# A decoder block's kernel: the order of its tail and of its first expert turns changed, and a flag read earlier

### What is the reference?

```python
h = h + jnp.concatenate([attn, conv], axis=-1) @ w_out[i]
y = moe(rms_norm(h, g_ffn[i]).reshape(B * S, D), w_router[i], b_router[i],
        w_up[i], b_up[i], w_down[i], b_down[i])
h = h + y.reshape(B, S, D)
gate = jax.nn.sigmoid((rms_norm(h, g_ple[i]) @ w_ple_gate[i]).astype(jnp.float32))
h = h + ((p[i] @ w_ple_proj[i]).astype(jnp.float32) * gate).astype(h.dtype)
...
return rms_norm(h, g_final)
# an expert:
h = x[toks] @ w_up[e] + b_up[e]
gt, lin = jnp.split(h, 2, axis=-1)
gt = jnp.minimum(gt, SWIGLU_LIMIT)
lin = jnp.clip(lin, -SWIGLU_LIMIT, SWIGLU_LIMIT)
act = gt * jax.nn.sigmoid(SWIGLU_ALPHA * gt) * (lin + 1.0)
return act @ w_down[e] + b_down[e]
```

### What does the change do?

- The flag is read by each engine at the start of the first pass (by SP after its first turn's issues) and not behind the pass.
- The first expert's splits are issued on ScalarE ahead of the softmax's exponential, its first low part on VectorE ahead of the bias adds; the first two chunks of the second turn are split within the first turn.
- The last expert's transposes stand on PE inside the down product of the expert before; its own down product writes banks 0 and 1; the transposes of `p` stand inside it; the projection follows directly.
- `y_rows` is loaded by slot: the first two results of each row once expert 29 is scattered, the third after expert 30, the fourth after expert 31, into buffers of their own.
- The gain `g_ple` is multiplied into the gate's weights as they are split, and the norm's factor is the scale of the sigmoid, so `z` is the transposed `h` itself. 
- The last tile's gate product, sigmoid, join, square and store are done in two halves of 512 columns.

```diff
-PROJ = (0, 2, 6, 4)
+PROJ = (2, 4, 0, 6)
...
         def steps(eng, one, read=False):
             one(0, 0)
+            more = more_rows(eng) if read else None
             one(1, 1)
...
+        def more_rows(eng):
             eng.wait_ge(flag_done, 1)
-            more = eng.value_load(flag[0:1, 0:1], min_val=0, max_val=1)
+            return eng.value_load(flag[0:1, 0:1], min_val=0, max_val=1)
...
-            sp.wait_ge(y_out, ybase * 16 + 16 * NE)
-            yv = y_rows.rearrange("(g k t p) n -> t g p k n", g=2, k=2, p=P)
-            for n in range(NT * 2):
-                if n >= 2:
-                    sp.wait_ge(yadd_done, 2 * (n - 1))
-                sp.dma_start(yb[n % 2], yv[n // 2, n % 2]).then_inc(s_yb[n % 2], 16)
+            scattered = [sp.snap(ybase * 16 + 16 * (NE - 3 + k)) for k in (1, 2, 3)]
+            yv = y_rows.rearrange("(k t p) n -> t p k n", k=TOP, p=P)
+            def rows_first(t):
+                sp.wait_ge(y_out, scattered[0])
+                sp.dma_start(y_first[t], yv[t, :, 0:2, :]).then_inc(s_yf[t], 16)
+            def rows_late(t, k):
+                sp.wait_ge(y_out, scattered[k - 1])
+                sp.dma_start(y_late[t], yv[t, :, k, :]).then_inc(s_yl[t], 16)
...
+            for t in range(NT):
+                sp.wait_ge(yadd_done, TOP * t + 3)
+                rows_late(t, 3)
+                if t == 0:
+                    rows_first(3)
...
+            for m in range(3):
+                split_first(m)
             act.wait_ge(rex_in, 1)
             nc.scalar.activation(rt[:, 128:256], rt[:, 128:256], ACT.Exp).then_inc(rex_out, 1)
+            split_first(3)
...
                     if first:
-                        if not lastp:
-                            x_hi_copy(e + 1, 1 - par)
+                        x_hi_copy(e + 1, 1 - par)
+                        for m in (UPC, UPC + 1):
+                            split(m, m, m // RAW)
                         sig(e)
                         return
...
+                for a in range(2):
+                    cols = slice(a * D, (a + 1) * D)
+                    nc.scalar.activation(split_hi(i)[:, cols], raw_slot(s)[:, cols], ACT.Copy,
+                                         scale=gcol[:, gains + a:gains + a + 1]).then_inc(hi_done if a else g_half, 1)
...
-                nc.scalar.activation(sgm[:, :], ps[:, g0:g0 + 2, :].rearrange("p a n -> p (a n)"), ACT.Sigmoid).then_inc(sg3_done, 1)
+                nc.scalar.activation(sgm, ps[:, g0:g0 + 2, :].rearrange("p a n -> p (a n)"), ACT.Sigmoid,
+                                     scale=st[:, 0, 8 + t:9 + t]).then_inc(sg3_done, 1)
...
                 if isinstance(b, int):
+                    lo(base, split_lo(0), split_hi(0), raw_slot(0))
                     for t in range(NT):
                         gates_bias(t)
-                lo(base, split_lo(0), split_hi(0), raw_slot(0))
                 x_lo_copy(0, 0)
...
             lo3(1, 0)
+            for k in range(3):
+                y_add(0, k)
+            lo3(2, 2)
+            y_add(0, 3)
+            lo3(3, 4)
+            z_lo_copy(0)
+            for k in range(3):
+                y_add(1, k)
+            lo3(4, 6)
...
                     for d in range(DNC):
-                        down(d, dn_chunk(base, e, d, last), slot8(par, (0 if last else UPC) + d))
+                        down(d, dn_chunk(base, e, d), slot8(par, UPC + d), 4)
+                        if d == 2 and end:
+                            a_transposed(s0 + e + 1)
...
+            for d in range(DNC):
+                if d == 0:
+                    pe.wait_ge(atlo_done, ybase * 2 + (2 * NE - 1))
+                if d == 2:
+                    pe.wait_ge(atlo_done, ybase * 2 + 2 * NE)
+                    p_transposed()
+                down(d, base + (C0 + RUN - DNC + d), RUN - DNC + d, 0)
...
             def z_transposed(t):
-                pe.wait_ge(xn3_done, t + 1)
+                pe.wait_ge(yadd_done, TOP * (t + 1))
...
+            for n in range(2):
+                for k in range(NK):
+                    i = gate_products([ps[:, 2 + n, :]], k, z_hi[:, 1, k, :], z_lo[:, 1, k, :],
+                                      split_hi(1 + k // 2), split_lo(1 + k // 2), NK, (n,))
                 i.then_inc(gated, 1)
```

More of the change, by code:

```diff
@@ L267, in build @@
         dn_free, y_done, y_out = sem("dn_free"), sem("y_done"), sem("y_out")
-        s_yb = [sem("s_yb0"), sem("s_yb1")]
+        s_yf = [sem(f"s_yf{t}") for t in range(NT)]
+        s_yl = [sem(f"s_yl{t}") for t in range(NT)]
         yadd_done, ptp_done, pphi_done, pplo_done = (sem(n) for n in ("yadd_done", "ptp_done", "pphi_done", "pplo_done"))
@@ L314, in raw_before, with steps @@
             return sum(raw1(c) == s % RAW for c in range(C0))
-        def steps(eng, one):
+        def steps(eng, one, read=False):
             one(0, 0)
+            more = more_rows(eng) if read else None
             one(1, 1)
@@ L324, in steps, with passes @@
             one(NE - 1, 1)
-        def passes(eng, run):
-            run(0)
+            return more
+        def more_rows(eng):
             eng.wait_ge(flag_done, 1)
-            more = eng.value_load(flag[0:1, 0:1], min_val=0, max_val=1)
+            return eng.value_load(flag[0:1, 0:1], min_val=0, max_val=1)
+        def passes(eng, run, more=None):
+            read = run(0)
+            more = read if more is None else more
             with eng.If(more > 0):
@@ L378, in ups @@
                         ring = slot8(par, u, first)
-                        if first and isinstance(b, int):
+                        if first:
                             if u < 2:
@@ new lines, in _ @@
+            rows_first(0)
+            rows_first(1)
+            weights(1)
+            weights(2)
+            sp.wait_ge(at_done, transposed)
+            sp.sem_inc(sp_waits)
+            for t in range(3):
+                rows_late(t, 2)
+            weights(3)
+            weights(4)
+            sp.wait_ge(lo_done, base + (C0 + RUN))
+            sp.sem_inc(sp_waits)
+            rows_first(2)
+            sp.wait_ge(ptp_done, 2)
+            rows_late(3, 2)
+            sp.wait_ge(xn_done, 2 * NT)
@@ L461, in _, with scatter @@
             nc.gpsimd.tensor_scalar(bup_raw[:, D:2 * D], bup_raw[:, D:2 * D], 1.0, None, ALU.add).then_inc(bup_one, 1)
+            def scatter(n, par):
+                wait(y_done, n + 1)
+                pool.indirect_dma_start(y_rows, bass.IndirectOffsetOnAxis(ap=dsti[:, par, 0:1], axis=0), y_sb[:, :], None,
+                                        bounds_check=TOP * SEQ - 1, oob_is_err=False).then_inc(y_out, 16)
             def run(b):
@@ L511, in one @@
                         gather(e + 1, 1 - par)
-                    if not (isinstance(e, int) and e < 2):
-                        scatter(e - 2, par)
+                    if not (isinstance(e, int) and e < 2 and isinstance(b, int)):
+                        scatter(s0 + e - 2, par)
                     if not (isinstance(e, int) and e == NE - 1):
@@ L519, in run @@
                 selector(0, 0)
+                more = more_rows(pool) if isinstance(b, int) else None
                 steps(pool, one)
-                scatter(NE - 2, 0)
-                scatter(NE - 1, 1)
-            passes(pool, run)
+                return more
+            more = passes(pool, run)
+            ybase = pool.snap(more * ((NB - 1) * NE))
+            scatter(ybase + (NE - 2), 0)
+            scatter(ybase + (NE - 1), 1)
         @block.scalar
@@ L747, in one @@
                     sp_chunk(UPC + 3)
[L749 to L762, removed]
                 def x_hi_copy(e, par):
@@ L775, in sig @@
                                          scale=ALPHA).then_inc(sig_done, 1)
-                for u in range(SPLIT):
-                    split(u, u, 0)
+                if not isinstance(b, int):
+                    a_hi_last(s0, base - DNC)
+                more = more_rows(act) if isinstance(b, int) else None
                 x_hi_copy(0, 0)
@@ L786, in run, with y_copy @@
                 one(NE - 1, 1)
[L787 to L793, removed]
+                return more
+            def y_copy(base, s0, e, par):
+                act.wait_ge(used, dn_chunk(base, e, DNC - 1) + 1)
+                if not (isinstance(e, int) and e == 0 and isinstance(s0, int)):
+                    act.wait_ge(y_out, 16 * (s0 + e))
+                act.wait_ge(act_done, s0 + e + 1)
+                nc.scalar.activation(y_sb[:, :], ps[:, 4:6, :].rearrange("p a n -> p (a n)"), ACT.Copy,
+                                     scale=gate_y[:, par, :]).then_inc(y_done, 1)
@@ new lines, in a_hi_half, with a_hi_copy, a_hi_last @@
+            def a_hi_half(n, q):
+                act.wait_ge(at_done, n * 2 + q + 1)
+                nc.scalar.activation(a_hi[:, 4 * q:4 * q + 4, :],
+                                     ps[:, 6 + q, :].rearrange("p (k c) -> p k c", k=4), ACT.Copy).then_inc(athi_done, 1)
```

(145 more changed lines are left out.)

310 lines of the change are left out of this document (162 added, 148 removed).

### What did one profiled run look like?

The page is one execution under the profiler, slowest core; times in us unless marked ns, Lnnn a source line. Parts: engine busy times, 40 slices in busy tenths (PEclk is TensorE's granted clock), DMA queues, the critical chain, the costliest instruction groups (busy, mean ns, idle before and its releaser), DMA issues.

```text
span 1634.5 us, 20873 instructions
## 1 busy us (share of the span) xinstructions
PE 1546.1 (95%) x6991; PEld 1259.5 (77%) x6991; DVE 1365.9 (84%) x1334; ACT 1047.7 (64%) x950; POOL 304.9 (19%) x262
## 2 busy tenths in 40 slices
PE   6798999978999999999999999999999999999786
PEld 5676777866888888888888888888888888888565
DVE  4497876677999999999999998999999989999565
ACT  4233554435777777777777777777777777777444
POOL 0031001011222222322232223222222222220000
PEclk9997789869999999999999999999999999999888
DMA  6111000447999999999999999999999999999551
GB/s 242 52 58 46 26 1 20 156 151 270 354 356 359 347 355 356 364 357 360 363 352 353 359 365 354 361 369 356 361 354 347 363 367 362 364 369 358 204 207 52
DMA packets 93285, 456.40 MB, mean 279 GB/s; under 512 B 13224, under 2 KB 13880, under 8 KB 60408
## 3 DMA queue, kind: packets, MB, share of 16 engines
q1 hardware_dynamic: 83664, 438.19, 71.7%
q0 software_dynamic: 9216, 16.80, 2.7%
q10 hardware_dynamic: 360, 0.86, 0.2%
HBM read 451.60 MB, written 20.97 MB: 289 GB/s over the span
## 4 chain that ended last, share of the span: by engine, by line
PE 86%; DVE 10%; ACT 2%; issue 1%; DMA 1%; SPq 0%; ACTq 0%; DVEq 0%
PE ps L1367 24%; PE ps L1369 24%; PE ps L1371 24%; PE ps L1683 2%; PE ps L1638 2%; PE ps L1645 2%; DVE w_lo L900 1%; DVE work L989 1%; DVE m L988 1%; DVE h L1311 1%; PE ps L1494 1%; PE ps L1521 1%; PE ps L1522 1%; PE ps L1523 1%; PE ps L1485 1%
## 5 line engine op out<-in xcount | busy, mean ns | idle before, releaser
L900 DVE TENSOR_TENSOR w_lo<-raw_a,w_hi 128x2048 fp32r<-128x2048 f32 (+1 forms) x268 | 612.7, 2304 | 101.9 <-ACT w_hi L549 99.8
L549 ACT ACTIVATE w_hi<-raw_a 128x2048 fp32r<-128x2048 f32 (+1 forms) x272 | 519.7, 1917 | 169.3 <-PE ps L1371 166.7
L900 DVE TENSOR_TENSOR w_lo<-raw_b,w_hi 128x2048 fp32r<-128x2048 f32 x128 | 293.0, 2289 | 46.3 <-ACT w_hi L549 46.2
L1367 PE MATMUL ps<-w_hi,x_hi 128*128 128x512 f32 x1024 | 288.9, 404 | 2.5 <-DVE w_lo L900 2.5
L549 ACT ACTIVATE w_hi<-raw_b 128x2048 fp32r<-128x2048 f32 x128 | 245.4, 1918 | 65.5 <-PE ps L1371 65.5
L1369 PE MATMUL ps<-w_lo,x_hi 128*128 128x512 f32 x1024 | 280.3, 396 | 0.0
L1371 PE MATMUL ps<-w_hi,x_lo 128*128 128x512 f32 x1024 | 279.5, 395 | 0.0
L1369 PEld LDWEIGHTS ps<-w_lo,x_hi 128*128 128x128 f32 x1024 | 193.4, 189 | 45.7
L1371 PEld LDWEIGHTS ps<-w_hi,x_lo 128*128 128x128 f32 x1024 | 193.0, 188 | 45.2
L1367 PEld LDWEIGHTS ps<-w_hi,x_hi 128*128 128x128 f32 x1024 | 186.5, 190 | 39.9 <-DVE w_lo L900 2.9
L1367 PE MATMUL ps<-w_hi,a_hi 128*128 128x512 f32 x512 | 161.7, 398 | 3.2 <-DVE a_lo L1218 3.2
(11 more groups left out here) (236 smaller groups left out, 1848.2 us busy)
## 6 DMA issues: line engine op xcount, KB each, us to landing
raw_a<-in_w_up_dram SPq DMA_DIRECT2D x192, 1024.0 KB, 6.8
raw_b<-in_w_up_dram SPq DMA_DIRECT2D x64, 1024.0 KB, 7.0
raw_b<-in_w_down_dram SPq DMA_DIRECT2D x64, 1024.0 KB, 7.1
raw_a<-in_w_down_dram SPq DMA_DIRECT2D x64, 1024.0 KB, 8.7
raw_a<-in_w_in_dram SPq DMA_DIRECT2D x4, 1024.0 KB, 5.3
raw_a<-in_w_out_dram SPq DMA_DIRECT2D x4, 1024.0 KB, 4.9
y_in<-y_rows SPq DMA_DIRECT2D x4, 1024.0 KB, 4.9
raw_a<-y_rows SPq DMA_DIRECT2D x4, 1024.0 KB, 5.5
```

The source lines that it names most:

```text
L549: nc.scalar.activation(dst[:, 0:width], raw[:, 0:width], ACT.Copy).then_inc(hi_done, 1)
L900: V.tensor_tensor(dst[:, 0:width], raw[:, 0:width], high[:, 0:width].bitcast(F32), ALU.subtract).then_inc(lo_done, 1)
L1367: mm(o, l_hi, r, start=start, stop=False)
```

### How long did it take before?

| | |
|---|---|
| median of 3 executions | 1631.32 us (1629.51 to 1637.09) |
| profiled execution, its own time | 1636.36 us |
| its span | 1634.5 us |
| PE, DVE, ACT, POOL busy | 95%, 84%, 64%, 19% |
| first expert's gather issued | 343.79 us |
| expert turns with PE busy throughout | 400 to 1520 us |
| last down product ends on PE | 1538.2 us |
| last matmul of the gate ends | 1623.8 us |

### What was predicted before the run?

TensorE was taken to bound the expert loop, with savings only at its two ends: 24 us at the tail (span 1634.5 to 1610.5 us) plus 4 us at the start, 28 us less, giving 1603 us, range 1594 to 1614.

### What happened to the run time?

Change in run time: -0.99%.

The changed kernel took 1618.78 us, median of 4 executions (1609.18 to 1621.95), against 1634.09 us of the kernel before beside it. The ratio is 0.9901, 95% interval 0.9872 to 0.9929: about 15 us less, where 28 were forecast, and outside the range of 1594 to 1614 us. The profiled execution took 1620.98 us, with a span of 1619.2 us.

A forecast was written before the change was run, and what follows sets the result against it.

The forecast's parts named there:

- The start of the loop: At the first and second experts, splits made earlier and fewer flag reads there were to save 4 us.
- the wait for weights of 2.48 us: At the second expert, a wait that the two splits made early were to remove.
- the wait of 2.58 us for the activation: At the second expert, a wait that the early splits were not expected to remove.
- The last down product 5 us earlier: At the loop's tail, earlier transposes and flag reads end the last down product near 1533 us instead of 1538.
- the wait for the activation's low halves (3.15 us): TensorE's wait before the last down product, with half-clock pairs behind it (0.85 us against 0.47), to be removed.
- The first gate product 15.5 us after the last down product: After the expert loop, the first gate product was to stand near 1548.5 us, the down product ending near 1533.
- four terms: Between last down product and first gate product: copy, scatter, a landing like the 6.61 us one, and one add.
- The half clock after that wait: In the gate stage, one half-clock stretch was allowed for, about 5 us together with one wait for an add.
- The four gate tiles in 53 us: Matmuls 45 us, three transpose sets 3 us, half clock and a wait about 5 us, ending at 1601.5 us.
- One wait for an add: In the four gate tiles, allowed for within about 5 us that also covered a half-clock stretch.
- the strongest way to no change: Row loads and adds over six late buffers stall four gate tiles 6.61 us each: 26 us, 1629 us; unchanged 0.03.
- The end, 9 us: From the last matmul to the span's end, halves were to shrink 10.7 us to about 9 us.

The follow-up runs named there:

- the experiment without that gap: The changed kernel with the body of the second pass (the branch this input does not take) left out; 1616.45 us, ratio 0.9900 to the kernel before.

### Why the prediction had the direction right and the size wrong

The main cause of the measured outcome, 15 us less of about 1634, is that PE stands less at the two ends of the expert loop. The greatest part lies between the last down product and the first gate product of the embedding: 31.0 us before, 22.0 us after, because three of the four result rows of the first tile are loaded, and their adds begun, before the last expert's are scattered, and the norm no longer stands between the adds and the transposes. With all those loads held until the last scatter the kernel took 1624.15 us, against 1618.78 us, and the gate's first transposes came 24.4 us after the down product in place of 15.8 (27.8 in the kernel before). The kernel before issued its first load of rows only at 1550.10 us, 9.9 us after the last scatter, because the load stood in SyncE's order behind another that waited for a split on VectorE, finished at 1549.60 us; no run puts that order back alone. The norm's part was not tested alone; in the traces the transposes start 4.0 us after the last add before, and 0.04 us after it in the changed kernel. The second part is at the second expert: with its first two splits put back into its own turn the kernel took 1625.13 us, and the stretch that they shorten was 15.2 us long in place of 9.9. Behind the last matmul another 2.3 us went (10.7 to 8.4 us), where the last tile is done in halves; no run tests that alone.

Point by point:

- **The start of the loop, forecast 4 us.** Right in size: the last turns stand 4.5 us earlier in the trace. It was said that the wait for weights of 2.48 us goes and the wait of 2.58 us for the activation stays, and both is so; the half clock behind them went too. The earlier splits at the first expert, which the 4 us were to include, gave nothing (68.5 us before and 68.7 us after, from the router's matmul to the second expert's bias matmul).
- **The last down product 5 us earlier by its place in the program.** Wrong, the first mis-sized term: from the transposes of expert 30's activation (in the last full turn) to the end of that product it measured 0.5 us less. (In the trace it ends at 1533.3 us, as the forecast had it, only because the start of the loop had gained 4.5 us; the forecast counted those apart.) The sum took the wait for the activation's low halves (3.15 us) and the half clock away, and put nothing in their place. The new order moves the engines' way past the body of the second pass from behind the last down product to ahead of it, and there TensorE, VectorE and ScalarE stand still for 2.6 to 3.0 us. With the body left out these stretches vanished, and PE came from expert 30's transposes to the projection in 38.8 us in place of 43.5: the 5 us of the forecast. Before, ScalarE stood for 2.69 us in the same way after the down product, but TensorE only 0.32 us, so the jump has no fixed price; why TensorE was spared there, no run shows. The Trainium skill says (Runtime: NRT & Kernel Launch, "Instruction fetch mechanics") that a taken branch to a target outside the fetched window holds the engine until the target is fetched. The trace agrees: from 1506 to 1520 us the queues of kind "instruction" moved 5 packets, and none in the matching stretch (1503 to 1517 us) without the body. That the flag is read early does not help: with the reads kept and the branch gone, the stall was gone.
- **The first gate product 15.5 us after the last down product.** Wrong, the largest miss: it measured 22.0 us. The forecast summed four terms, the copy, the scatter, a load of 6.61 us and an add, and put the gate product right behind them. These four measured 15.7 us together, but not by the sizes it named: the load took 4.59 us, and the scatter, for which it gave no figure, 7.78 us. That the four came out is luck. What the sum put at nothing is the work between the add and the gate product: the transposes and the six groups of pairs of the projection's last tile, 6.2 us. At full clock the same work took 3.7 us; the rest is the half clock after TensorE's wait of 7.38 us.
- **The late scatter in that chain.** The prediction named no queue. The change issues 5.5 MB of loads from 1527 to 1531 us, and the scatter issued at 1535.41 us lands behind them; scatter and load took 12.4 us. With 3.0 MB of them put behind the scatter, the two took 6.5 us, the gate transposes came 5.9 us sooner after the projection's start, and the gate product stood 13.6 us after the down product. The Trainium skill says (DMA: Bandwidth & Descriptors, "Issuing engines are not separate DMA queues") that transfers of all issuing engines run on the same 16 DMA engines and interleave; the trace agrees, for here GpSimd's scatter lands later behind SyncE's loads. A forecast of such a landing needs the bytes issued ahead of it, not only a landing from elsewhere in the trace.
- **The half clock after that wait.** The forecast had one stretch of it, within the gate stage. It came twice: ahead of that stage, where the transposes took 1.97 us in place of 1.04 and the last projection tile ran most of its pairs at 0.85 us, and again at the last gate tile, whose transposes took 1.58 us after a wait of 2.77 us.
- **The four gate tiles in 53 us.** It measured 55.4 us. One wait for an add was allowed for; there were three stretches, of 1.7, 2.8 and 0.8 us, all gone when the fourth rows of tiles 2 and 3 no longer shared a buffer with their third rows. The prediction named waits for row loads as the strongest way to no change, with a whole landing of 6.61 us for each of four tiles and six late buffers; there are four, and it happened at half strength, on two tiles (3.19 and 4.17 us on VectorE). With the two loads sent to free buffers the kernel took 1609.46 us, and the first gate transposes to the end 62.1 us in place of 70.1.
- **The end, 9 us.** 8.4 us, right.
- **The range.** It ended at 1614 us, 11 us above the forecast, while the three terms above missed by 4.5, 6.5 and 2.4 us, all to one side: each stage was taken to become about as short as its work. With the body left out, the 3.0 MB put behind the scatter and the two loads sent to free buffers, all in one kernel, it took 1604.36 us. That this is close to the forecast 1603 is partly two misses that cancel: 18.4 us in place of 15.5 up to the first gate product, and 47.9 us in place of 53 from there to the last matmul.

What a wait costs on its engine is not what its removal saves. The stall taken away alone gave 1.6 us of its 4.8, since scatter and load grew from 12.4 to 16.1 us. Together with the other two edits the tail became 16.0 us shorter, about the sum of the three alone (1.6, 8.6 and 5.7 us): the rest of the 4.8 us did not come back there either. In that kernel the last 2 MB ahead of the scatter were issued 4 us before it, the scatter took 5.12 us, and TensorE did the first gate transposes at half clock again (1.97 us).

### What carries over to other kernels?

When work is moved across a branch or to an earlier place, list what now stands ahead of it on each engine, a jump over a large body included, and what transfers are in flight when its own is issued. A wait taken off an engine counts only up to the next thing that ends last; look for the transfer at the head of the next stage before counting it. And where loads alternate between few buffers, ask which add frees the buffer: a buffer left by an earlier tile needs no further memory and was worth 8 us here. Last, when a chain is summed up to a stage, count the work that stands between its last link and that stage; here it was 6.2 us.

### What did the runs show of the hardware?

- Jumping over the body of the second pass goes with idle time of 2.60 us on ScalarE, 2.89 us on VectorE and 2.95 us on TensorE (2.90 to 3.02 us in four traces), put down to "issue"; without the body these are gone. It is no fixed price: TensorE shows 0.32 us in the kernel before, where the jump stands behind the last down product.
- The same scatter of 128 rows of 1024 lands in 3.20 us with 2 MB or 2.5 MB of loads from another engine issued some 8 us or more before it, in 5.12 us with 2.5 MB issued about 4 us before it, and in 7.78 to 8.69 us behind a burst of 5.5 MB.
- After PE stood for 2.95 us ahead of the last down product, its pairs of matmuls took 0.85 us for about 3 us, where pairs at full clock take 0.47: the level of 1.2 GHz in place of 2.4. In the experiment without that gap the granted clock was 1.00 throughout the stretch.
